# A decoder trunk on one core: first token tile of the attention's output projection ahead of the second, and the expert choice made tile by tile

**Profiler page.** One profiled execution on the slowest core, in us unless ns is written; L12 is line 12 of the kernel. 1 busy time (PEld: TensorE's weight loads), 2 busy tenths in 40 slices (PEclk: granted clock), 3 DMA queues, 4 the chain that ended last, 5 costly groups with the idle time before them and its releaser, 6 DMA issues.

```text
span 1363.4 us, 19869 instructions
## 1 busy us (share of the span) xinstructions
PE 1301.5 (95%) x6182; PEld 1052.1 (77%) x6182; DVE 1062.5 (78%) x1419; ACT 906.5 (66%) x1268; POOL 61.5 (5%) x94
## 2 busy tenths in 40 slices
PE   7999988999998899699999999999999999999996
PEld 7988867788887765478888888888888888888884
DVE  6975775655556243699899999999999998998998
ACT  5666853444442343187888878878878888888784
POOL 4000110000000000200000000000000000000000
PEclk9999999999999899799999999999999999999998
DMA  9642225565544231599999999999999999999992
GB/s 354 227 155 94 94 75 188 165 217 182 183 157 128 80 138 48 201 343 381 353 383 383 323 410 384 342 399 376 346 407 367 349 403 352 377 376 338 408 398 99
DMA packets 103726, 374.23 MB, mean 274 GB/s; under 512 B 12032, under 2 KB 12288, under 8 KB 103040
## 3 DMA queue, kind: packets, MB, share of 16 engines
q1 hardware_dynamic: 100512, 362.11, 71.3%
q0 software_dynamic: 3168, 11.54, 3.2%
HBM read 365.74 MB, written 7.86 MB: 274 GB/s over the span
## 4 chain that ended last, share of the span: by engine, by line
PE 87%; DVE 6%; ACT 3%; issue 2%; DMA 1%; POOL 1%; POOLq 0%; SPq 0%; ACTq 0%; DVEq 0%
PE ps L529 26%; PE ps L531 25%; PE ps L530 25%; PE ps L521 3%; PE ps L897 2%; PE ps L958 2%; DVE w_lo L1334 1%; ACT w_hi L1017 1%; ACT work L1074 1%; PE ps L865 1%; DMA raw<-w_xbc_dram 1%; PE ps L927 1%; POOL pow_out_t L460 0%; DVE bn L1495 0%; DVE h_lo L1519 0%
## 5 line engine op out<-in xcount | busy, mean ns | idle before, releaser
L1750 DVE TENSOR_TENSOR w_lo<-raw,w_hi 128x1024 fp32r<-128x1024 f32 x528 | 635.2, 1223 | 58.8 <-ACT w_hi L1264 46.2
L1264 ACT ACTIVATE w_hi<-raw 128x1024 fp32r<-128x1024 f32 x528 | 555.8, 1060 | 101.6 <-PE ps L531 97.6
L529 PE MATMUL ps<-w_hi,h_hi 128*128 128x512 f32 (+1 forms) x976 | 391.2, 401 | 8.2 <-DVE h_lo L1519 4.8
L531 PE MATMUL ps<-w_hi,h_lo 128*128 128x512 f32 (+1 forms) x976 | 381.0, 390 | 0.0
L530 PE MATMUL ps<-w_lo,h_hi 128*128 128x512 f32 (+1 forms) x976 | 379.4, 389 | 0.0
L529 PEld LDWEIGHTS ps<-w_hi,h_hi 128*128 128x128 f32 x976 | 183.7, 188 | 43.9 <-DVE h_lo L1519 4.2
L531 PEld LDWEIGHTS ps<-w_hi,h_lo 128*128 128x128 f32 x976 | 183.6, 188 | 39.7
L530 PEld LDWEIGHTS ps<-w_lo,h_hi 128*128 128x128 f32 x976 | 184.2, 189 | 35.1
L529 PE MATMUL ps<-w_hi,hid_hi 128*128 128x512 f32 x440 | 176.2, 400 | 3.2 <-DVE hid_lo L1544 1.5
L1017 ACT ACTIVATE w_hi<-raw 128x1024 fp32r<-128x1024 f32 (+1 forms) x134 | 138.1, 1044 | 61.5 <-PE ps L531 54.7
L530 PE MATMUL ps<-w_lo,hid_hi 128*128 128x512 f32 x440 | 174.7, 397 | 0.0
(11 more groups left out here) (288 smaller groups left out, 1199.8 us busy)
## 6 DMA issues: line engine op xcount, KB each, us to landing
raw<-w_moe_gu_dram SPq DMA_DIRECT2D x356, 512.0 KB, 5.6
raw<-w_moe_dn_dram SPq DMA_DIRECT2D x176, 512.0 KB, 5.8
raw<-w_ffn_gu_dram SPq DMA_DIRECT2D x44, 512.0 KB, 4.4
raw<-w_xbc_dram SPq DMA_DIRECT2D x24, 512.0 KB, 9.8
raw<-w_ffn_dn_dram SPq DMA_DIRECT2D x22, 512.0 KB, 4.6
raw<-w_z_dram SPq DMA_DIRECT2D x16, 512.0 KB, 4.3
raw<-w_out_dram SPq DMA_DIRECT2D x16, 512.0 KB, 3.4
ln_gb<-ln_gb_dram SPq DMA_DIRECT2D x4, 1024.0 KB, 8.0
```

The costliest lines, as they stand in the source:

```text
L529: mm(outp, a[0], b[0], start=first, stop=False)
L531: return mm(outp, a[1], b[0], start=False, stop=last)
L1264: A(w_hi[:, (S_MOE + r) % NPART, :], unit(R_MOE + r), ACT.Copy).then_inc(hi_done, 1)
L1750: TT(w_lo[:, (S_MOE + r) % NPART, :], unit(R_MOE + r), w_hi[:, (S_MOE + r) % NPART, :].bitcast(F32), ALU.subtract)\
```

**Old kernel.**

| | us |
|---|---|
| median of 3 runs | 1360.99 (1360.52 to 1361.16) |
| the profiled execution | 1365.18 |
| its span, first to last instruction | 1363.4 |
| output projection | 524.86 to 552.6 |
| from its end to the first expert's first product | 552.6 to 580.15 |
| experts, from there on | about 780 |

**Task.**

```python
mix = o.reshape(bsz, s, MLA_N_HEADS * MLA_V) @ w_o
h = layer_norm(DN_ALPHA * h + mix, ln_g[layer, 0], ln_b[layer, 0])
logits = (h @ w_router).astype(jnp.float32) + b_router
top_val, top_idx = lax.top_k(logits, TOP_K)
top_w = jax.nn.softmax(top_val, axis=-1)
gates = jnp.einsum("bsk,bske->bse", top_w, jax.nn.one_hot(top_idx, N_EXPERTS, dtype=jnp.float32))
for e in range(N_EXPERTS):
    out = out + gates[..., e:e + 1] * swiglu(x, w_gate[e], w_up[e], w_down[e])
h = layer_norm(DN_ALPHA * h + out, ln_g[layer, 1], ln_b[layer, 1])
```

**Patch.** The output projection's 32 products run in another order: all 16 of tile 0, then heads 0 to 3 of tile 1, then the turning of tile 0's rows, heads 4 and 5 of tile 1, the router's product of tile 0, and heads 6 and 7. After the last product, and at two later places, PE multiplies constants with no use of the result (`idle_products`: 9, 4 and 3 products, of two passes each). The router's logits are made with tokens on partitions: the stationary operand is a 128x128 block of the rows, the moving one has 16 columns (high and low weights side by side in one tensor, `wrt`) or 8. The copy by DVE and the turning back are gone. The choice is a function `route(t)`, run for tile 0 ahead of tile 1's layer norm and for tile 1 behind it. The counts of earlier tokens are two products (four passes) over both tiles. DVE adds their parts. The difference of the two logits, the exponential and the gates stand behind the choice of tile 1. ACT starts on the first half of the gathered rows when that half is there (`gat_half`).

```diff
+            def idle_products(bank, n):
+                for _ in range(n):
+                    mm(ps[:, bank, 0:2 * P], tri[:], causal_add[:], start=True, stop=True)
...
-            for h, t in tile_by_tile(0, AH):
+            def mixer_rows(h, t):
                 if t == 0:
                     pe.wait_ge(*full(R_O + h))
                 for f in range(2):
...
                     last.then_inc(direct_used, 1)
                 elif h == AH - 1:
                     last.then_inc(tile0_mm, 1)
-            for t in range(NT):
-                to_channel_major(t, 2)
-            turned(4, NE, (wrt_hi, wrt_lo), hT_done, 6 * NT - 1, 4).then_inc(rt_mmT, 1)
-            pe.wait_ge(rt_T_ready, 1)
-            turn_back(4, NE, logits_T).then_inc(rt_mm, 1)
+            def router(t):
+                for k in range(KD):
+                    if k % 4 == 0:
+                        pe.wait_ge(hT_done, 2 * (2 * NT + t) + k // 4 + 1)
+                    mm(ps[:, 4 + t, 0:2 * NE], h_hi[:, k, tok(t)], wrt[:, k, :], start=(k == 0), stop=False)
+                    last = mm(ps[:, 4 + t, 0:NE], h_lo[:, k, tok(t)], wrt_hi[:, k, :], start=False, stop=(k == KD - 1))
+                last.then_inc(rt_mm, 1)
+            for h in range(AH):
+                mixer_rows(h, 0)
+            for h in range(4):
+                mixer_rows(h, 1)
+            to_channel_major(0, 2)
+            mixer_rows(4, 1)
+            mixer_rows(5, 1)
+            router(0)
+            mixer_rows(6, 1)
+            mixer_rows(7, 1)
+            idle_products(3, 9)
+            to_channel_major(1, 2)
+            router(1)
+            idle_products(6, 4)
             pe.wait_ge(chosen_done, 1)
-            mm(ps[:, 5, 0:NE], stri[:], chosen[:, 0, :], start=True, stop=True)
-            group(ps[:, 5, NE:2 * NE], [(stri[:], chosen[:, 1, :]), (ones[:], chosen[:, 0, :])])
-            mm(ps[:, 5, 2 * NE:3 * NE], ones[:], chosen_sum[:], start=True, stop=True).then_inc(pos_mm, 1)
+            mm(ps[:, 5, 2 * NE:4 * NE], stri[:], chosen[:].rearrange("p t e -> p (t e)"), start=True, stop=True)
+            mm(ps[:, 5, 4 * NE:6 * NE], ones[:], chosen[:].rearrange("p t e -> p (t e)"), start=True, stop=True)\
+                .then_inc(pos_mm, 1)
...
+            idle_products(6, 3)
             gather(0)
...
             dve.wait_ge(tile0_mm, 3)
             ln_sums(2, 0, h_tok, out_banks((4, 5)))
             ln_apply(2, 0, h_tok)
+            h_low(0, 2)
+            step(route(0))
             dve.wait_ge(direct_used, AH)
             ln_sums(2, 1, h_tok, out_banks((6, 7)))
             ln_apply(2, 1, h_tok)
-            h_low(0, 2)
             h_low(1, 2)
...
+            route(1).then_inc(chosen_done, 1)
             TT(gap[:], top_v[:, :, 1], top_v[:, :, 0], ALU.subtract).then_inc(gap_done, 1)
...
+            dve.wait_ge(row_init, 3)
             dve.wait_ge(gap_exp, 1)
...
+            step(V.tensor_copy(chosen_sum[:], ps[:, 5, 4 * NE:5 * NE]))
+            step(TT(rank[:], ps[:, 5, 3 * NE:4 * NE], chosen_sum[:], ALU.add))
+            STT(posm[:, 0, :], ps[:, 5, 2 * NE:3 * NE], 1.0, chosen[:, 0, :], ALU.add, ALU.mult)
+            step(STT(posm[:, 1, :], rank[:], 1.0, chosen[:, 1, :], ALU.add, ALU.mult))
```

More of the change, by code:

```diff
@@ L123, in build_kernel @@
         rows = sb("rows", [P, 3 * NH + NE + HR])
-        wrt_hi, wrt_lo = sb("wrt_hi", [P, KD, NE], F32R), sb("wrt_lo", [P, KD, NE], F32R)
+        wrt = sb("wrt", [P, KD, 2 * NE], F32R)
+        wrt_hi, wrt_lo = wrt[:, :, 0:NE], wrt[:, :, NE:2 * NE]
         pos_i = sb("pos_i", [P, NT], I32)
@@ L228, in build_kernel @@
         row_f, row_idx = carve(1), carve(2).bitcast(I32)
-        logits_T = carve(SEQ)
         ps = ctx.enter_context(nc.psum_tensor("ps", [P, 8, 512], F32))
@@ L243, in build_kernel @@
         dve_step, = sems("dve_step")
-        (dt_mmT, dt_T_ready, rt_mmT, rt_T_ready) = sems("dt_mmT dt_T_ready rt_mmT rt_T_ready")
+        (dt_mmT, dt_T_ready, gat_half) = sems("dt_mmT dt_T_ready gat_half")
         (dt_mm, dt_abs, dt_exp, la_ready, cum_mm, cum_ready, decays) = sems(
@@ L920, in gather @@
                                  [(h_tok[:, t, k * P:(k + 1) * P], pick[:, t, :]) for t in range(NT)])
+                    if k == 3:
+                        last.then_inc(gat_half, 1)
                 last.then_inc(m_gat, 1)
@@ L1050, in _ @@
                     act.wait_ge(wrt_in, 16)
-                    A(wrt_hi[:], w_rt, ACT.Copy).then_inc(small_hi, 1)
+                    A(wrt_hi, w_rt, ACT.Copy).then_inc(small_hi, 1)
                 if m == 8:
@@ L1247, in _, with expert_rows_high @@
             A(gap_e[:], gap[:], ACT.Exp).then_inc(gap_exp, 1)
-            def expert_rows_high(i):
-                act.wait_ge(m_gat, i + 1)
+            def expert_rows_high(i, gathered=None):
                 for b in range(2):
+                    if b == 0 and gathered is not None:
+                        act.wait_ge(gathered, 1)
+                    else:
+                        act.wait_ge(m_gat, i + 1)
                     A(h_hi[:, 4 * b:4 * b + 4, 0:P], ps[:, 2 + b, :].rearrange("p (k c) -> p k c", k=4), ACT.Copy)\
@@ L1257, in _ @@
             n_items = act.snap(n_extra + NE)
-            expert_rows_high(0)
+            expert_rows_high(0, gat_half)
             with act.Fori(0, n_items) as i:
@@ L1402, in _ @@
                     dve.wait_ge(small_hi, 2)
-                    TT(wrt_lo[:], w_rt, wrt_hi[:].bitcast(F32), ALU.subtract).then_inc(small_lo, 1)
+                    TT(wrt_lo, w_rt, wrt_hi.bitcast(F32), ALU.subtract).then_inc(small_lo, 1)
                 if m == 9:
@@ L1644, in _, with route @@
                 low(R_MOE + r, S_MOE + r)
+            def route(t):
+                dve.wait_ge(rt_mm, t + 1)
+                step(TT(logits[:, t, :], ps[:, 4 + t, 0:NE], b_rt, ALU.add))
+                step(TT(logits[:, t, :], ps[:, 4 + t, NE:2 * NE], logits[:, t, :], ALU.add))
+                step(V.max(top_v[:, t, :], logits[:, t, :]))
+                step(V.max_index(top_i[:, t, :], top_v[:, t, :], logits[:, t, :]))
+                step(V.tensor_copy(top_f[:, t, :], top_i[:, t, 0:2]))
+                for k in range(2):
+                    ins = TS(one_hot[:, k, t, :], slot_iota[:, 0:NE], top_f[:, t, k:k + 1], None, ALU.is_equal)
+                step(ins)
+                return TT(chosen[:, t, :], one_hot[:, 0, t, :], one_hot[:, 1, t, :], ALU.add)
             dve.wait_ge(tile0_mm, 3)
@@ L1650, in _ @@
             ln_apply(2, 1, h_tok)
-            h_low(0, 2)
             h_low(1, 2)
[L1654 to L1665, removed]
-            TT(gap[:], top_v[:, :, 1], top_v[:, :, 0], ALU.subtract).then_inc(gap_done, 1)
[L1667 to L1672, removed]
+            route(1).then_inc(chosen_done, 1)
+            TT(gap[:], top_v[:, :, 1], top_v[:, :, 0], ALU.subtract).then_inc(gap_done, 1)
+            dve.wait_ge(row_init, 3)
             dve.wait_ge(gap_exp, 1)
@@ L1681, in _ @@
             dve.wait_ge(pos_mm, 1)
-            step(STT(posm[:], ps[:, 5, 0:NT * NE].rearrange("p (t e) -> p t e", t=NT), 1.0, chosen[:], ALU.add, ALU.mult))
+            dve.wait_ge(chosen_done, 1)
+            step(V.tensor_copy(chosen_sum[:], ps[:, 5, 4 * NE:5 * NE]))
+            step(TT(rank[:], ps[:, 5, 3 * NE:4 * NE], chosen_sum[:], ALU.add))
+            STT(posm[:, 0, :], ps[:, 5, 2 * NE:3 * NE], 1.0, chosen[:, 0, :], ALU.add, ALU.mult)
+            step(STT(posm[:, 1, :], rank[:], 1.0, chosen[:, 1, :], ALU.add, ALU.mult))
             step(TS(posm[:], posm[:], -1.0, None, ALU.add))
@@ L1697, in _ @@
             picks(0)
-            step(TS(over[:], ps[:, 5, 2 * NE:3 * NE], float(P), None, ALU.is_gt))
+            step(TT(over[:], ps[:, 5, 5 * NE:6 * NE], chosen_sum[:], ALU.add))
+            step(TS(over[:], over[:], float(P), None, ALU.is_gt))
             V.tensor_reduce(ctl_f[:, 0:1], over[:], axis=AX.X, op=ALU.add)
```

**Estimate beforehand.** PE was taken to bound the kernel, so the seam ahead of the experts reaches the end undiminished. +12.2 up to tile 1 complete less 2.7 behind it gives +9.5 us, added to the median: 1370.5 us, range 1366.0 to 1374.0.

**Effect.** Change in run time: +0.73%.

| | before | after |
|---|---|---|
| median of the runs, us | 1361.11 (5 runs, 1360.52 to 1365.30) | 1372.79 (5 runs, 1370.42 to 1375.01) |
| ratio of the runs, 95% interval | 1 | 1.0073 [1.0054, 1.0093] |
| span of the profiled execution, us | 1363.4 | 1371.0 |
| start of the projection in it | 524.86 | 521.93 |
| start of tile 1's layer norm, from there | 27.77 | 39.19 |

The change makes the kernel 0.7% slower. (The ratio is that of all the runs, not of the two medians.) The profiled execution of before had a stretch of low clock from 461 to 468 (granted clock 0.54) that after's did not have (1.00), and its projection starts 2.93 us later; for that reason the two traces are compared from the start of the projection. From that start to the first turning of hidden rows in the experts, after is 10.2 us longer, and from the same start to the end of the span 10.5 (849.1 against 838.5).

The account below looks back on a forecast made before the run.

Parts of the forecast that it names:

- hole before the turning: PE's idle time in the projection, from 545.6 to 552.2 ahead of tile 0's turning: 6.6 us.
- choice, from that norm: Start of tile 1's choice on DVE after its layer norm starts: 9.55 us if the full clock holds.
- The wait: DVE's low part of block 3, its ring place freed late, holds tile 0's layer norm to 546.4, then PE; 90%.
- The clock behind the hole: PE in the projection after the hole: 5.5 us of low clock, 552.2 to 557.7, taken from the earlier 4.99 us hole.
- part 1: The projection's new order, up to tile 1 complete: 564.8 instead of 552.6, +12.2 us, bounds +9.7 and +13.9.
- The router: Tile 0's router inside the projection: 16 passes, each loading a new 128-column block, 1.9 us; cheaper weight loads not borne out.
- The tail: Behind tile 1, up to the first expert's turning: 2.7 us gained, between 4.1 at full clock and 1.3 at low.
- The lower bound of 1.3: Behind tile 1 at low clock: gather held until 18.0, first expert's turning at 34.5, only 1.3 us gained.
- Rival 1: Projection: the wait does not bind, tile 0's layer norm starts at 538.8; -1.2 to +1.6 us, 1361.2 in the middle; 7%.
- Rival 2: Neither the wait nor the write of moe_acc binds; first expert product 6.3 us sooner, -3.4 us, 1357.6; 3%.
- Rival 3: The projection's hole costs no clock and the fills keep it up: +5.6 us, 1366.6; 15%.
- Rival 4: Behind tile 1 the fills don't keep the clock up: +12.2 - 1.3 = +10.9 us, 1371.9; 20%.

Follow-up runs that it names:

- low3_late: The changed kernel with one line of DVE's program moved: block 3's low part behind the choice for tile 0, not ahead of tile 0's layer norm; ratio to before 1.0003.
- low3_late_scale_fill13: low3_late with moe_acc scaled right behind tile 1's layer norm and 13 instead of 9 filling products ahead of the second turning; ratio to before 0.9981.
- order_only: The kernel before with only the projection's products reordered, all of tile 0 then all of tile 1, both turnings still behind them; ratio to before 0.9990.
- hole_only: order_only plus tile 0's turning put behind 24 of the 32 products, with no router, choice, fill or count moved; ratio to before 1.0079.

**Why the prediction held, and the step that failed.**

The prediction was 1370.5 us in a range of 1366.0 to 1374.0. The median of the runs is 1372.79; by the ratio of the runs it is 1360.99 x 1.0073 = 1370.9. The wait and the path of the loss were right; the gain of the tail was not, and two errors of opposite sign brought the sum nearer. By its steps, times from the start of the projection:

| step | forecast | measured |
|---|---|---|
| block 3's load issued | 15.8 | 15.75 |
| tile 0's sums start | 21.5 | 21.41 |
| hole before the turning | 6.6 | 6.35 |
| low clock past the restart | 5.5 | 4.3 |
| eight passes behind the turning | 5.2 | 4.31 |
| router of tile 0 | 1.9 | 2.10 |
| tile 1's norm, against before | +12.2 | +11.4 |
| choice, from that norm | 9.55 (11.25 at the low clock) | 11.85 |
| end of the scaling, from that norm | 19.95 | 22.91 |
| gain of the tail | 2.7 | 1.2 |
| sum | +9.5 | +10.2 |

**The wait** was right in place, cause and size. In after the finished product of tile 0 stands for 7.5 us behind a low part with which it has nothing to do, and low3_late, where that low part comes behind it and the hole is gone, shows that only its place in DVE's program made it stand. The Trainium skill ("TensorE: Matmul & The Clock Gate", section "Architectural detail: the array is 16× 32×32, not 1× 128×128") has the vector engine as strictly in order; this trace agrees.

**The clock behind the hole** was mis-sized: I carried over 5.5 us from a shorter hole, and it was 4.3. It makes the eight passes 0.9 us shorter than forecast, most of the 0.8 by which part 1 came out too long; the router's 0.2 and smaller differences at the hole, the turning and the last passes nearly cancel.

**The router** was near. Cheaper weight loads do not show: a load of split operands takes 192 ns here, and one pass follows another every 0.11 us.

**The tail** is the step that failed: "I take one of two stretches low and the middle: 2.7". There was only one stretch, and it covered all that mattered, turning, router, fill and counts; the gather alone was back at the full clock. So the choice came 2.30 us later than at the full clock, and DVE waited 0.65 for counts that stood behind filling products at the low clock; those two make the 2.96 by which the scaling missed its forecast, but for a hundredth. It ended 22.91 us behind the norm, only 1.2 before the 24.10 of the kernel before, and as both kernels take 11.7 from there to the turning in the experts, that 1.2 is the gain. The lower bound of 1.3 was met by another way than its working: there the slow gather was to be late, here it was the write (ACT released at 590.76, the turning 4.99 later), with a gather 2.6 us faster than before that nobody waited for. What the prediction named as late next, POOL's write, with a hole before the turning and ACT waiting for POOL, is what the rows show. `gat_half` was not tried by itself; what it could shorten lies ahead of the first expert product, and that product came 3.4 us earlier than before, to be followed by the stop of 2.09.

The two errors, -0.8 and +1.5, have opposite signs; that the sum is nearer than its terms is luck.

**The rivals.** Rival 1, the wait that doesn't bind, was not what the change does, but low3_late makes it so: -1.2 to +1.6 was worked out, +0.7 is in the trace and 1.0003 in the runs. Rival 2, without the write too, was put at -3.4; low3_late_scale_fill13 has -3.1, though it needed the longer fill for half of that. Rival 3, no low clock, is excluded by the granted clock of 0.50. Rival 4, fills that don't keep the clock up, put at +10.9, describes the tail up to the counts as it went; the gather ran at the full clock.

**What to carry to other kernels.**

Before consumers are put in another order, look up what their buffers are freed for: the gain of having a tile complete 5 us earlier was lost because a load further on, for another stage, now got its ring place 12 us later (15.75 from the start of the projection instead of 3.73), and an engine that took its work in program order stood waiting for that load, with the finished tile behind it. Put work that depends on a late transfer behind everything that is ready without it; the same wait cost nothing until something on the critical engine was queued behind it (order_only against hole_only). And price a repair by what is late next, since here neither the faster gather nor the fills were worth anything that the runs can tell until the write behind them had been moved.

**What the runs showed of the hardware.**

The length of a low-clock stretch did not go with the length of the idle time ahead of it. In after the clock fell inside the hole of 6.35 us (granted clock 0.82 from 546 to 547), and PE ran 4.3 us at 1.2 GHz past its end. The gap of 2.05 had 18 filling passes at 2.4 GHz ahead of it and short passes behind it; there the clock fell as PE restarted (1.00 from 566 to 567), and PE was at 1.2 GHz for 10 us, though it was busy for 8.44 of the 9 us from 568 to 577. In low3_late_scale_fill13 the gap was 0.25, with one of 1.20 ahead of the router, and a stretch of about 3.4 us came all the same, behind the short router passes (560.26 to 562.07). What decides the length, these runs do not show. The stretches of that run:

```profile
559.00:561.00 2.00, 0.80 (x8) 0.74 (x7) 1.80 (x3) 0.63 (x2) 2.00 (x6) 1.00 1.00 406
561.00:564.00 3.00, 3.00 (x18) 2.66 (x19) 1.51 (x10) 0.00 (x0) 1.39 (x3) 0.81 1.00 377
564.00:566.00 2.00, 2.00 (x8) 1.82 (x7) 1.45 (x8) 0.20 (x1) 0.00 (x0) 0.50 1.02 397
```

Passes of 16 and of 8 columns follow one another at the same distance, 0.11 us at the full clock and 0.21 at the low one, so their columns do not set it. That their weight loads do is my reading and was not tested; these do take longer at the low clock. The groups of weight loads in after, tile 0's router (555 to 558, granted clock 1.00), then tile 1's (569 to 573, 0.50); busy us and mean ns of one:

```profile
L915 PEld LDWEIGHTS ps<-wrt,h_hi 128*128 128x128 f32 x8 | 1.5, 192 | 0.2 <-issue 0.2
L916 PEld LDWEIGHTS ps<-wrt,h_lo 128*128 128x128 f32 x8 | 1.5, 192 | 0.2 <-issue 0.2
```
```profile
L916 PEld LDWEIGHTS ps<-wrt,h_lo 128*128 128x128 f32 x8 | 2.7, 334 | 0.0
L915 PEld LDWEIGHTS ps<-wrt,h_hi 128*128 128x128 f32 x8 | 2.6, 328 | 1.0 <-DVE h_lo L1548 1.0
```

So the same sixteen passes took 2.10 us for tile 0 and 3.44 for tile 1 (569.35 to 572.79): the router that was put behind the fills is the one that ran slow.
